# Projections of rows that aren't normalised: 1/rms applied when a product leaves PSUM

**Profile.** The page is one execution under the profiler, slowest core; times in us unless marked ns, Lnnn a source line. Parts: engine busy times, 40 slices in busy tenths (PEclk is TensorE's granted clock), DMA queues, the critical chain, the costliest instruction groups (busy, mean ns, idle before and its releaser), DMA issues.

```text
span 3764.0 us, 61671 instructions
## 1 busy us (share of the span) xinstructions
PE 3464.9 (92%) x25613; PEld 3312.0 (88%) x25613; DVE 1918.7 (51%) x2449; ACT 1271.8 (34%) x1842; POOL 526.9 (14%) x569
## 2 busy tenths in 40 slices
PE   3878999999999789989999999998899899999997
PEld 3877989999999689978988888887779899999996
DVE  4552577755775555625233233432225677547764
ACT  3312344433333434405333332111113444333333
POOL 0000000000000000010255553255450000000000
PEclk7985999999999899959999988788798999999998
DMA  4542567767776455430555555554455577567653
GB/s 147 165 164 64 171 166 202 195 195 213 202 195 199 140 166 180 146 114 24 148 142 158 151 145 162 136 157 138 134 143 173 144 182 182 168 195 181 181 162 107
DMA packets 635573, 596.41 MB, mean 158 GB/s; under 512 B 20398, under 2 KB 579450, under 8 KB 634759
## 3 DMA queue, kind: packets, MB, share of 16 engines
q1 hardware_dynamic: 591279, 434.97, 40.3%
q0 software_dynamic: 44144, 159.33, 14.6%
HBM read 586.59 MB, written 25.08 MB: 163 GB/s over the span
## 4 chain that ended last, share of the span: by engine, by line
PE 87%; DVE 4%; issue 2%; ACT 2%; another core or an unknown queue 2%; DMA 2%; PEld 1%; SPq 0%; PEldq 0%; DVEq 0%; ACTq 0%; POOL 0%; POOLq 0%
PE acc L696 19%; PE acc L697 19%; PE acc L698 19%; PE acc L1055 4%; PE sc L1094 4%; PE acc L1112 4%; PE tp L1047 3%; PE acc L1057 3%; PE acc L1056 3%; PE acc L1076 2%; PE sc L1012 1%; PE sc L1018 1%; PEld sc L931 1%; DVE wL L1673 1%
## 5 line engine op out<-in xcount | busy, mean ns | idle before, releaser
L696 PE MATMUL acc<-xH,wH 128*128 128x264 f32 (+1 forms) x4480 | 1281.7, 286 | 55.2 <-DVE xL L1724 38.0
L1673 DVE TENSOR_TENSOR wL<-wraw,wH 128x1024 fp32r<-128x1024 f32 (+2 forms) x816 | 903.6, 1120 | 779.4 <-ACT wH L1305 774.5
L697 PE MATMUL acc<-xL,wH 128*128 128x264 f32 (+1 forms) x4480 | 1276.7, 285 | 0.0
L698 PE MATMUL acc<-xH,wL 128*128 128x264 f32 (+1 forms) x4480 | 1276.1, 285 | 0.0
L1305 ACT CAST wH<-wraw 128x1024 fp32r<-128x1024 f32 (+2 forms) x816 | 785.4, 965 | 1326.2 <-PE acc L698 1246.6
L696 PEld LDWEIGHTS acc<-xH,wH 128*128 128x128 f32 x4480 | 851.1, 190 | 58.6 <-issue 58.5
L697 PEld LDWEIGHTS acc<-xL,wH 128*128 128x128 f32 x4480 | 851.7, 190 | 0.0
L698 PEld LDWEIGHTS acc<-xH,wL 128*128 128x128 f32 x4480 | 849.0, 190 | 0.0
L2049 DVE TENSOR_TENSOR kTL<-tp,kTH 128x512 fp32r<-128x512 f32 x256 | 176.8, 692 | 664.0 <-ACT kTH L1496 484.8
L696 PE MATMUL acc<-hidH,wH 128*128 128x264 f32 x1408 | 399.4, 284 | 0.4 <-DVE wL L1673 0.4
L698 PE MATMUL acc<-hidH,wL 128*128 128x264 f32 x1408 | 399.3, 284 | 0.0
(11 more groups left out here) (322 smaller groups left out, 3638.6 us busy)
## 6 DMA issues: line engine op xcount, KB each, us to landing
wraw<-in_w_gu SPq DMA_DIRECT2D x176, 1024.0 KB, 8.8
wraw<-in_w_down SPq DMA_DIRECT2D x64, 768.0 KB, 6.2
wraw<-in_w_down SPq DMA_DIRECT2D x64, 640.0 KB, 5.5
wraw<-in_w_out SPq DMA_DIRECT2D x32, 1024.0 KB, 7.7
wraw<-in_w_kv SPq DMA_DIRECT2D x24, 1024.0 KB, 6.5
wraw<-in_w_mem_kv SPq DMA_DIRECT2D x16, 1024.0 KB, 7.7
wraw<-in_w_in_a SPq DMA_DIRECT2D x16, 1024.0 KB, 7.6
ring<-in_cache_mem_kv SPq DMA_DIRECT2D x32, 512.0 KB
```

Of the source, the lines that this page charges most:

```text
L696: mmul(o, wh[:, k, m, :], high(kk), start=first, stop=False)
L697: mmul(o, wh[:, k, m, :], low(kk), start=False, stop=False)
L698: mm = mmul(o, wl[:, k, m, :], high(kk), start=False, stop=last)
L1673: v.tensor_tensor(lo, raw, hi.bitcast(F32), ALU.subtract).then_inc(s_split, 1)
```

**Starting point.**

| | before |
|---|---|
| time, median of 3 runs | 3760.78 us (3759.56 to 3786.08) |
| the profiled execution: its time, its span | 3765.79 us, 3764.0 us |
| TensorE matmul busy | 3464.9 us, 92 % |
| TensorE weight loads | 3312.0 us, 88 % |
| VectorE busy | 1918.7 us, 51 % |
| ScalarE busy | 1271.8 us, 34 % |
| GpSimd busy | 526.9 us, 14 % |
| granted clock, mean | 0.92 |
| chain that ended last: TensorE, VectorE, issue, ScalarE, DMA | 87 %, 4 %, 2 %, 2 %, 2 % |

**Reference program.**

```python
def rmsnorm(x, g):
    xf = x.astype(F32)
    y = xf * lax.rsqrt(jnp.mean(xf * xf, -1, keepdims=True) + EPS)
    return (y * g.astype(F32)).astype(x.dtype)
def swiglu(h, w_gu, w_down):
    a, b = jnp.split(h @ w_gu, 2, axis=-1)
    return (jax.nn.silu(a) * b) @ w_down
def mem_kv_proj(mem, g, w):
    B, M = mem.shape[:2]
    return (rmsnorm(mem, g) @ w).reshape(B, M, 2, N_MEM_HEADS, MEM_HEAD_DIM)
...
        h = rmsnorm(x, g_mix[l])
        if l < N_A:
            u = h @ w_in_a[l]
            z, nb = causal_pool_mix(u[..., :MAIN_W], pool_bufs[l], pos, pool_grp_w[l], pool_scale[l])
...
        else:
            j = l - N_A
            u = h @ w_in_b[j]
            q = rope(u[..., :MAIN_W].reshape(B, S, N_HEADS, HEAD_DIM), pos).reshape(B, S, N_KV, GQA, HEAD_DIM)
            gates = jax.nn.sigmoid((u[..., MAIN_W:MAIN_W + GATE_W] + b_gate[j]).astype(F32))
...
        mo = mem_attend(qm.reshape(B, S, N_MEM_HEADS, MEM_HEAD_DIM), mem_kv[l])
        x = x + jnp.concatenate([z, mo], -1) @ w_out[l]
        x = x + swiglu(rmsnorm(x, g_ffn[l]), w_gu[l], w_down[l])
```

**Modification.** The high and low parts are made of the rows times their gain alone. The factor 1/rms is a number for each row, so it is multiplied in where an accumulator is taken out of PSUM (`keep`, the memory rows, the gates; in the FFN once ahead of the exponential, once more for the product with the second half). The sums of squares and the roots run between the units of the product that they belong to. The rows of `mem_prompt` come in earlier, into buffers of their own; the transposes of the projected memory rows are made between the units of the product that follows; the split of the mixed rows takes turns with that of the first weights. The split ahead of the FFN begins before the last residual block. The first round of several products is unrolled. GpSimd gathers one tile at a time, with a semaphore for each of 12 places, where it had gathered four. In layer 0 the squares of the memory rows are made by GpSimd.

```diff
-            def split_stream(src, dst, n, k, r, ready=False):
-                def unscaled(c):
-                    if ready:
-                        dve.drain().then_inc(s_unscaled, 1)
-                    else:
-                        v.tensor_tensor(dst[:, c:c + 4, 0:n], src[:, c:c + 4, 0:n], bc(r[:, 0:n], 1, 4), ALU.mult).then_inc(s_unscaled, 1)
-                    dve.wait_ge(s_unscaled, up(cnt, "unscaled"))
...
+            def split_x(src, n, k, c0, c1):
+                for c in range(c0, c1):
+                    dve.wait_ge(s_x_hi, up(cnt, "x_hi"))
+                    v.scalar_tensor_tensor(xL[:, c, 0:n], src[:, c, 0:n], gcol(k)[:, c:c + 1], xH[:, c, 0:n].bitcast(F32),
+                                           ALU.mult, ALU.subtract).then_inc(s_h_ready, 1)
-            def split_mixed():
+            def mixed_low(stage):
                 dve.drain().then_inc(s_mixed, 1)
+                def group(q):
                     dve.wait_ge(s_x_hi, up(cnt, "x_hi", 4))
+                    v.tensor_tensor(xL[:, 4 * q:4 * q + 4, :], u[:, 4 * q:4 * q + 4, :], xH[:, 4 * q:4 * q + 4, :].bitcast(F32), ALU.subtract).then_inc(s_h_ready, 4)
+                low_parts(stage, 0, KC, group)
             def keep(dst, n):
                 def taken(i, s, b):
-                    v.tensor_scalar(dst[:, ds(i * (2 * NS) + 2 * s, 2), 0:n], acc[:, b:b + 2, 0:n], 1.0, None, ALU.mult).then_inc(s_acc_free, 1)
+                    v.tensor_tensor(dst[:, ds(i * (2 * NS) + 2 * s, 2), 0:n], acc[:, b:b + 2, 0:n], bc(rstd[:, 0:n], 1, 2), ALU.mult).then_inc(s_acc_free, 1)
...
             def memory(l):
                 if l == 0:
+                    dve.wait_ge(s_exps, up(cnt, "exps"))
                     square_sum(T)
-                rms(rstd, T)
-                square_sum(MEM)
-                rms(rstdm, MEM)
-                low_parts(f"mem{l}", 0, KC)
-                split_stream(memT, hM, MEM, GMEM[l], rstdm)
+                    low_parts("mem0", 0, KC, lambda q: split_x(memT, MEM, GMEM[0], 4 * q, 4 * q + 4))
+                else:
+                    split_x(memT, MEM, GMEM[1], 0, KC)
+                def norms(n):
+                    if n == (2 if l else 0):
+                        rms(rstd, T)
...
-                gemm(f"mem{l}", taken, then="kv" if l else "ua")
-                split_stream(xT, hF, T, GKV if l else GMIX[0], rstd)
+                k = GKV if l else GMIX[0]
+                gemm(f"mem{l}", taken, then="kv" if l else "ua", beside=norms, unrolled=1, last=lambda: split_x(xT, T, k, 0, 4))
+                split_x(xT, T, k, 4, KC)
...
             def ffn(l):
-                rms(rstd, T)
-                split_stream(xT, hF, T, GFFN[l], rstd)
+                split_x(xT, T, GFFN[l], 8, KC)
+                def norms(n):
+                    if n == 2:
+                        rms(rstd, T)
                 def hidden(i, s, b):
+                    a, e, r, f = (scratch[:, k, :] for k in range(4))
+                    v.tensor_tensor(a, acc[:, b, 0:T], rstd[:, 0:T], ALU.mult).then_inc(s_silu_in, 1)
+                    dve.wait_ge(s_silu_in, up(cnt, "silu_in"))
+                    v.tensor_tensor(r, a, rstd[:, 0:T], ALU.mult).then_inc(s_dve_step, 1)
...
# TensorE
-                norm_sum(T, 1 if l == 0 else 2)
+                if l:
+                    pe.wait_ge(s_mem_rows, 64)
...
-                norm_sum(MEM, 1)
-                gemm_x(f"mem{l}", MEM)
-                blocks_out()
-                for tt in range(2):
-                    for v in range(2):
-                        to_rows(lambda j: (mvT if v else mkT)[:, j, tt * 128:(tt + 1) * 128], 128)
+                gemm_x(f"mem{l}", MEM, beside=norms, unrolled=1)
+            def memory_rows(l):
+                def turned(n):
+                    if n in ROWS_OUT:
+                        k = ROWS_OUT.index(n)
+                        if k == 0:
+                            pe.wait_ge(s_acc_free, BLOCKS[f"mem{l}"])
+                        to_rows(lambda j: (mvT if k % 2 else mkT)[:, j, k // 2 * 128:(k // 2 + 1) * 128], 128)
...
# ScalarE, ahead of the FFN
-                root(rstd, T)
-                gained(hF, T, GFFN[l], f"out{l}")
+                act.wait_ge(s_unit_done, 4 * GEMM[f"out{l}"][2])
+                act.wait_ge(s_acc_free, BLOCKS[f"out{l}"] - 1)
+                gained(xT, T, GFFN[l], 0, KC - 2)
+                act.wait_ge(s_acc_free, BLOCKS[f"out{l}"])
+                gained(xT, T, GFFN[l], KC - 2, KC)
...
# GpSimd
-            def compress_quad(q):
-                if q >= SLOTS:
-                    pool.wait_ge(s_turned, 4 * (q - SLOTS + 1))
+            def compress_rows(t):
+                if t >= 4 * SLOTS:
+                    pool.wait_ge(s_turned, t - 4 * SLOTS + 1)
```

More of the change, by code:

```diff
@@ L169, in scored_by, with gathered_at @@
     return max([-1] + [KEY_SLOT[t, half] for half in (0, 1) if (t, half) in KEY_SLOT])
-def quad_needed():
+def gathered_at():
     at = {}
[L174 to L179, removed]
+    for first, slots in ((0, KEY_SLOT), (SIDE_T, VALUE_SLOT)):
+        for (t, _), a in slots.items():
+            if WIN_T <= a < SIDE_T:
+                at.setdefault(t, []).append(first + a)
     return at
-QUAD_AT = quad_needed()
+GATHERED_AT = gathered_at()
 def paged(q):
@@ L289, in trunk_program @@
         s_x_hi = sem("x_hi")
-        s_unscaled = sem("unscaled")
+        s_mem_in = [sem(f"mem_in{k}") for k in range(4)]
+        s_mem_rows = sem("mem_rows")
+        s_mem_squares = sem("mem_squares")
+        s_silu_in = sem("silu_in")
         s_wg_scaled = sem("wg_scaled")
@@ L447, in trunk_program @@
         ropet = scratch
+        mem_rows = [[ring[:, 1 + k // 2, 2048 + k % 2 * 1024:][:, 0:1024] for k in range(4)],
+                    [memv[:, :, :].rearrange("p t n -> p (t n)"), mkT[:, :, :].rearrange("p h t -> p (h t)"),
+                     stg[:, :, :].rearrange("p t n -> p (t n)"), work[:, 20 * T:20 * T + 1024]]]
+        ROWS_OUT = (2, 5, 8, 11)
         def C(name):
@@ L670, in loaded, with gemm @@
                 pe.wait_ge(s_load[s], loaded_at(stage, s, i))
-            def gemm(stage, high, low, n, kper=KC, parts=1, parts_of_x=None, beside=None):
+            def gemm(stage, high, low, n, kper=KC, parts=1, parts_of_x=None, beside=None, unrolled=0):
                 def one_round(i):
@@ L703, in one_round, with gemm_x @@
                             cnt["blocks"] = cnt.get("blocks", 0) + 1
-                if beside:
-                    for i in range(GEMM[stage][1]):
+                for i in range(unrolled):
+                    one_round(i)
+                if GEMM[stage][1] - unrolled > 1:
+                    with rounds_of(pe, cnt, GEMM[stage][1] - unrolled, {"blocks": NS // parts, "split": 4 * NS}) as i:
                         one_round(i)
-                else:
-                    with rounds_of(pe, cnt, GEMM[stage][1], {"blocks": NS // parts, "split": 4 * NS}) as i:
-                        one_round(i)
-            def gemm_x(stage, n=T, beside=None):
+                elif GEMM[stage][1] > unrolled:
+                    one_round(unrolled)
+            def gemm_x(stage, n=T, beside=None, unrolled=0):
                 base = cnt.get("h_ready", 0)
@@ L1307, in high_parts, with gemm @@
                     if beside:
-                        beside(4 * (s - 1) + q)
-            def gemm(stage, then=None, lead=False, block=None, more={}):
+                        beside(n + q)
+            def gemm(stage, then=None, lead=False, block=None, more={}, beside=None, unrolled=0):
                 kper, rounds = kper_of(stage), GEMM[stage][1]
@@ L1313, in gemm @@
                     high_parts(stage, 0, kper)
-                if rounds > 1:
-                    with rounds_of(act, cnt, rounds - 1, {"hi": 4 * NS, **more}) as i:
-                        for s in range(NS):
+                first = unrolled * NS
+                for s in range(first):
+                    if s + 1 < rounds * NS:
+                        high_parts(stage, s + 1, kper, beside, 4 * s)
+                    elif then:
+                        high_parts(then, 0, kper_of(then), beside, 4 * s)
+                    if block:
+                        block(0, s)
+                left = rounds - unrolled
+                if left > 1:
+                    with rounds_of(act, cnt, left - 1, {"hi": 4 * NS, **more}) as i:
+                        for s in range(first, first + NS):
                             high_parts(stage, s + 1, kper)
@@ L1319, in gemm @@
                                 block(i, s)
-                for s in range(NS):
-                    if s < NS - 1:
-                        high_parts(stage, NS * (rounds - 1) + s + 1, kper)
+                for s in range(first, first + NS if left else first):
+                    if s < first + NS - 1:
+                        high_parts(stage, NS * (left - 1) + s + 1, kper)
                     elif then:
@@ L1325, in gemm, with gained @@
                     if block:
```

(127 more changed lines are left out.)

190 lines of the change are left out of this document (95 added, 95 removed).

**Forecast.** TensorE was taken as bound by the seams between products, where the change acts: 105 us of waits plus 18 for the clock plus 5 for finer gathers less 12 of new waits gave 116 us, so 3645 us, between 3610 and 3690.

**After the run.** New time over old: 0.9578, so faster.

The changed kernel takes 3613.51 us (median of 10 runs, 3589.73 to 3647.14) against 3763.18 us for the kernel before in the same comparisons: ratio 0.9578, 95 % interval 0.9541 to 0.9614, about 150 us less. The ratio is taken over the fast runs alone (one of the ten fell into a slower state), so it isn't quite the quotient of the two medians, 0.960.

What follows compares the result with a forecast made beforehand.

Steps and rivals of the forecast that it cites:

- the seams between the products: Between two products: 105 us of TensorE's waits gone, 18 us from the clock, less 12 us of new waits.
- finer gathers: GpSimd's gathers one tile at a time: 5 us gained, with no reason given.
- The clock: At seams, some 50 us of busy time near 0.6; half the loss returning, 15 to 20 us, summed as 18.
- the two slow stretches: Signs for the clock term: clock 0.60 from 60 to 90 us and 0.59 from 1260 to 1280 us.
- The wait for the first chunks of the rows: Low parts at L1724: of 38.0 us, 12 stay for the first four chunks, 26 gained.
- the new waits: First weights, ScalarE's copies of the memory rows, a residual block before chunks 14 and 15: 12 us lost.
- The sums of squares: TensorE's waits for them at seams go whole: 35.9 us, counted as 36.
- The waits behind the last residual block: At L731, most of 13.8 us goes: 13 gained.
- The waits for ScalarE's staging of the projected memory rows: Rows of mkT and mvT turned between units: about 18 of 23.9 us go.
- The mixed rows: Splitting them in turn with the weights gains 12 of 17.1 us.
- The way to a slower kernel: 88 hidden blocks' extra VectorE passes show, 70 us; seams give only 40; near 3790 us; chance of slower 0.03.

**Why the prediction fell short.**

The forecast was 3645 us, a gain of 116 us, made of 111 us at the seams between the products and 5 us for finer gathers. The measured gain is 150 us. Its direction and most of its terms at the seams were right; one term was far too small and two too large. The total came within 35 us only because these misses partly cancel.

**The main cause of the gain beyond the forecast: the order of the gathers in GpSimd's queue, through the length of their runs.** The step that failed is the term of 5 us for finer gathers, which was put down without a reason. Put alone into the kernel before, with TensorE's waits for them, the gathers took it from 3763.92 to 3693.20 us, 71 us; with all else of the change but grouped gathers the kernel took 3679.84 us. Issued in groups of four for two branches in turn, the gathers came in runs of up to sixteen back to back, and at the end of one such run TensorE did 3.2 us of work in 12. Interleaved tile by tile, with the places still freed by fours, no run was longer than ten, and the kernel took 3632.35 us; with each gather held back to nine tiles ahead instead of twelve it took 3606.83 us. So neither the lead nor the finer waits of TensorE matter much (waits for four tiles with single gathers: 3624.67 us). Nor was any tile late: before the first instruction on a gathered group TensorE is idle for 1.4 us in all, while seven runs of eleven or more gathers hold 37 of the 70.5 us that it is idle in the loop before. What the forecast missed is that a gather can cost time without being waited for. This time stood in the waits under other names: "issue" (13.8 us at one line, most of it between matmuls of one tile), and a late ScalarE or VectorE (12.9 and 15.9 us, the latter with one wait of 9.9). The chain of waits called 6.1 % of the loop before "another core or an unknown queue", and 2.9 % after. That the length of the runs does it is read from where the idle time lies; no run changed the length without the order. Why a long run stops the engines stays open.

**The clock added to that term, and gave almost nothing at the seams.** In the loop TensorE's idle time fell by some 37 us and its busy time, for the same instructions, by some 36 us, since the granted clock rose from 0.95 and 0.84 in the two halves to 0.97 and 0.89. The stalls of 12 and 10 us there had been followed by 10 us at 0.50 and at 0.54. With the gathers alone changed, busy time in the loop fell by 18 us and idle time by 43, so how much the clock adds differs from run to run. Outside the loop busy time fell by about 5 us (2482.4 to 2477.5), where 18 were forecast. That term was sized too high in its own working: 50 us of busy time at 0.6 would be 30 us at full clock, and half of the 20 us between them is 10, not 15 to 20. And in the two slow stretches that it was read from, TensorE was busy for only 12.6 of 30 us and 5.8 of 20 us: most of these stretches was idle time, which had no work to speed up.

**The wait for the first chunks of the rows was sized too low.** It was to fall from 38.0 to 12 us and fell to 30.5. There are now six such waits; without the longest, five of 3.9 us on average: the first four chunks are still split only after the last unit, by two engines in turn. The longest, 11.1 us at the start, has a cause that the forecast didn't see. GpSimd's pass that squares the memory rows (4096 columns, 7.01 us) and the first pass of VectorE that splits weights ran into each other (the changed kernel's lists of both engines):

```profile
42.20 7.01 POOL L1624 TENSOR_TENSOR work<-work 128x4096 f32<-128x4096 f32 x1 [40.06 <-DVE work L1770]
```

```profile
42.77 7.53 DVE L1726 TENSOR_TENSOR wL<-wraw,wH 128x1024 fp32r<-128x1024 f32 x1 [0.66 <-ACT wH L1330]
50.22 1.66 DVE L1775 SCALAR_TENSOR_TENSOR xL<-work,gT,xH 128x256 fp32r<-128x256 f32 x4
51.80 1.21 DVE L1726 TENSOR_TENSOR wL<-wraw,wH 128x1024 fp32r<-128x1024 f32 x1
```

The VectorE pass takes 7.53 us where its fellows take 1.127 on average, and it ends 1.09 us after GpSimd's (50.30 and 49.21 us): it seems to have stood still until GpSimd was done. The first product waits for it, so about 6.4 us (7.53 - 1.127) of the kernel lie there. The Trainium skill, page "SBUF — State Buffer", section "SBUF: two separate sides", says that a VectorE operation with two SBUF inputs and a GpSimd operation that reads SBUF share a port pair as an exclusive lock, and that the later one fully blocks. This trace agrees: VectorE's pass starts 0.57 us after GpSimd's and ends 1.09 us after it. No run took the pass away from GpSimd.

**What the new waits cost was about right, 12 us forecast, but they came in part from elsewhere.** There are 9.0 us for weights (0.4 before) and 3.7 us for ScalarE's copies of the memory rows (0.6 before). The largest is a collision that was not forecast. The memory rows of layer 1 are now fetched by GpSimd's queue at the end of a product of the FFN, together with a 2 MB copy, just when the next product's first weights are due (the changed kernel's DMA issues from 1112 to 1138 us; KB, median us to landing):

```profile
wraw<-in_w_down SPq DMA_DIRECT2D x4, 640.0 KB, 15.0
out<-in_cache_win_kv POOLq DMA_DIRECT2D x1, 2044.0 KB, 8.3
memv<-in_mem_prompt POOLq DMA_DIRECT2D x1, 512.0 KB, 10.8
mkT<-in_mem_prompt POOLq DMA_DIRECT2D x1, 512.0 KB, 12.2
```

Those weights take 15.0 us to land, against 5.7 over the whole page, and TensorE waits 7.0 us in the middle of the FFN, where the kernel before had waited 0.4 us at most. No run moved this fetch, so that it delays the weights is read from the trace alone.

**What held.** The sums of squares left the seams: 36 us forecast, 34 measured (35.9 to 1.9). The waits behind the last residual block: 13 forecast, 11.5 measured (13.8 to 2.3). The waits for ScalarE's staging of the projected memory rows: 18 forecast, 18.6 measured (23.9 to 5.3); with only the transposes of these rows put back ahead of the next product, the kernel took 3628.36 us, 15 us more. The mixed rows: 12 forecast, 9.7 measured (17.1 to 7.4). Beyond the waits at the first chunks (7.5 instead of 26) and the clock (5 instead of 18) little is missing: 111 - 18.5 - 13 is 79.5 us, the seams' share by the starts of the instructions is 80.4 (152.7 of the two profiles less 72.3), and the run with grouped gathers gave 84.

**The way to a slower kernel didn't come.** It was that two more VectorE passes in each of the 88 hidden blocks would show, with some 70 us. VectorE is indeed busier there, 158.51 us of 200 between 500 and 700 us against 144.78, but TensorE stays at 200.00 of 200 at clock 1.00 in both: the passes cost nothing.

**What to carry to other kernels.**

Where one queue issues gathers for two consumers that go in step, issue them in the order of use, piece by piece, and look at how many run back to back. Here groups of four made runs of up to sixteen, and single gathers in their place gave 71 us though no tile had been late, nearly as much as everything done at the seams gained (84 us). A short list of waits that names no gather doesn't show that the gathers are free: look also for gaps between instructions that have no wait between them. A factor that belongs to a row of the output can wait until the accumulator is taken out, and its sum and root then run beside the product that they scale; VectorE had room for the extra pass. When work is moved off a seam to another engine or queue, look at what runs there at that time: a pass of GpSimd beside VectorE's, and a fetch beside the next weights, each took back some 6 or 7 us, by the trace.

**What the runs showed of the hardware.**

- A VectorE subtraction of two SBUF operands beside a GpSimd multiplication of 7.01 us took 7.53 us instead of 1.127 us, and ended 1.09 us after it (one instance).
- In the loop before, TensorE stopped and stuttered from the ninth to fourteenth gather of six runs of 15 or 16 back-to-back gathers (34.7 us idle in and just behind them), between matmuls of one tile as well as at waits for ScalarE and VectorE. In kernels whose runs had at most ten gathers the loop had 28 to 38 us of idle time instead of 70 to 77.
- The profile shows such a stall as "issue", as "another core or an unknown queue", or as another engine that itself started 10.3 us after the product it waited for.
- The two longest stalls of the loop, about 10 us each, were followed by 10 us at a granted clock of 0.50 and 0.54. The time follows the mean clock: ten runs of the changed kernel lie between 3589.73 us, at a mean clock of 0.948, and 3647.14 us, at 0.933.
